# Attention round in a new order, probabilities by query block, sums over whole units, pool product in a gate group's bank

## What was changed

Probabilities of a unit lie at the columns of their query blocks (`pc = q0 * 128`) instead of packed from column 0, so the masked corner and the bias move with them, and the unit without a corner becomes the fifth of the round. The row sums of a unit are one pair of products over all 512 columns, with `ones_bf` as the weights; where a unit has halo blocks (tile A, first half), they go by segment, with `hfl`, a bf16 copy of the core's halo flag. `Vt` holds V alone, and its eviction is one ScalarE instruction instead of two. The pool product becomes two 64-column products side by side, writes the bank that the next gate group will use and does not advance the rotation. The round's issue order is new: the product of the previous round's last unit, two score products, the division, four gate chunks, and so on.

```diff
-            vview = Vt[:, vs, :].rearrange("p (a c) -> p a c", c=192)
-            vheads = Vt[:, vs, :].rearrange("p (a t d) -> p a t d", t=3, d=64)[:, :, 0:3:2, :]
-            bview = bank_ap(b).rearrange("p (a e d) -> p a e d", a=4, e=2)
-            P.op("act", (lambda e: e.activation(out=vheads, in_=bview, func=AF.Copy)),
+            P.op("act", (lambda e: e.activation(out=Vt[:, vs, :], in_=bank_ap(b), func=AF.Copy)),
                 reads=[B_bank[b]], writes=[B_v[vs]])
-            src = ones64 if full else hflagt
-            P.op("act", (lambda e: e.activation(
-                out=vview[:, :, 64:128], in_=src.unsqueeze(1).to_broadcast([128, 4, 64]), func=AF.Copy)),
-                reads=[B_cc], writes=[B_v[vs]])
...
-            mm_group(bank_ap(b), [(ring[:, sl, g * 128:(g + 1) * 128], MX[:, g, cols])],
-                     [B_mx[g], B_ring[sl]], b)
+
+            def fn(t):
+                ins = None
+                for e in range(2):
+                    w0 = g * 128 + 64 * e
+                    ins = t.matmul(ps[64 * e:64 * e + 64, b * 512:(b + 1) * 512], ring[:, sl, w0:w0 + 64], MX[:, g, cols],
+                                   start=True, stop=True)
+                return ins
+            P.op("pe", fn, reads=[B_mx[g], B_ring[sl]], writes=[B_bank[b]])
...
-        UNITS = [([(-1, 0, 4)], (0, 128, 128), True),
-                 ([(0, 0, 4)], (0, 256, 0), False),
-                 ([(1, 1, 3), (-4, 0, 1)], (0, 256, 0), True),
-                 ([(2, 2, 2), (-3, 0, 2)], (0, 256, 0), True),
-                 ([(3, 3, 1), (-2, 0, 3)], (0, 128, 0), True)]
+        UNITS = [([(-1, 0, 4)], (0, 128, 128), 448),
+                 ([(1, 1, 3), (-4, 0, 1)], (128, 256, 0), 64),
+                 ([(2, 2, 2), (-3, 0, 2)], (256, 256, 0), 192),
+                 ([(3, 3, 1), (-2, 0, 3)], (384, 128, 0), 320),
+                 ([(0, 0, 4)], (0, 256, 0), None)]
...
                 def fn(t):
                     ins = None
-                    pc = 0
+                    for c0, c1, flag in sums:
+                        for e in range(2):
+                            ins = t.matmul(ps[64 * e:64 * e + 64, OB[1] * 512 + c0:OB[1] * 512 + c1],
+                                           hfl[:] if flag else ones_bf[:, 0:64], pap[:, e * 512 + c0:e * 512 + c1],
+                                           start=(u == 0), stop=(u == 4), skip_group_check=True)
                     for (dj, q0, nq) in segs:
                         vs = (base + dj) % KT_BLOCKS
-                        n = nq * 128
-                        for half in range(2):
-                            for e in range(2):
-                                l0 = p * 192 + (64 if half else 128 * e)
-                                ins = t.matmul(ps[64 * e:64 * e + 64, (OB[half] * 512 + q0 * 128):(OB[half] * 512 + q0 * 128 + n)],
-                                               Vt[:, vs, l0:l0 + 64], pap[:, e * 512 + pc:e * 512 + pc + n],
-                                               start=(u == 0), stop=(u == 4), skip_group_check=True)
-                        pc += n
+                        c0, c1 = q0 * 128, (q0 + nq) * 128
+                        for e in range(2):
+                            l0 = p * 128 + 64 * e
+                            ins = t.matmul(ps[64 * e:64 * e + 64, OB[0] * 512 + c0:OB[0] * 512 + c1],
+                                           Vt[:, vs, l0:l0 + 64], pap[:, e * 512 + c0:e * 512 + c1],
+                                           start=(u == 0), stop=(u == 4), skip_group_check=True)
                     return ins
...
-                    pool_w(slw, g, s, DB[nxt("dense", 2)])
+                    pool_w(slw, g, s, DB[rot["dense"]])
             for i in range(0, n, 5):
-                if not i:
-                    d(1)
+                if i:
+                    issue_PV(i - 1)
                 else:
-                    pool_one()
+                    d(2)
                 issue_S(i)
+                issue_S(i + 1)
                 tick()
-                if i:
-                    issue_zero(i - 1)
-                    d(1)
-                    issue_PV(i - 2)
-                    issue_PV(i - 1)
-                issue_S(i + 1)
-                issue_zero(i)
-                tick()
-                d(2)
-                issue_S(i + 2)
                 if divide:
                     divide.pop(0)()
+                issue_zero(i)
+                d(4)
+                tick()
+                issue_S(i + 2)
+                issue_PV(i)
                 issue_zero(i + 1)
-                d(4)
-                issue_PV(i)
                 issue_S(i + 3)
+                issue_PV(i + 1)
                 issue_zero(i + 2)
                 tick()
                 d(1)
-                issue_PV(i + 1)
                 issue_S(i + 4)
+                issue_PV(i + 2)
                 issue_zero(i + 3)
-                issue_PV(i + 2)
                 tick()
-                if i == n - 5:
-                    pool_one()
+                d(3)
+                pool_one()
+                if i < n - 5:
+                    issue_PV(i + 3)
+                tick()
```

More of the change, by code:

```diff
@@ L26 @@
 KT_BLOCKS = 12
-VROW = 768
+VROW = 512
 SLOT_SIZES = {}
@@ L208, in build_nc @@
         Vt = sb("Vt", [128, KT_BLOCKS, VROW], BF16)
+        hfl = sb("hfl", [128, 64], BF16)
         biasT = sb("biasT", [128, 8, 256], F32)
@@ L227, in build_nc @@
         hflagt = cct[:, 320:384]
-        ones64 = cct[:, 384:448]
         ASUB = NJ * 512
@@ L287, in build_nc @@
         B_cc = Buf("cc")
+        B_hfl = Buf("hfl")
         B_g32 = Buf("g32")
@@ L760, in w_in_phase @@
                 sl = load_slot("INV")
+                P.op("act", lambda e: e.activation(out=hfl[:], in_=hflagt, func=AF.Copy), reads=[B_cc], writes=[B_hfl])
                 for tb in range(4):
@@ L920, in fn @@
                     ins = None
-                    pc = 0
                     for (dj, q0, nq) in segs:
+                        pc = q0 * 128
                         col = ((base + dj) % KT_BLOCKS) * 128
@@ L944, in issue_zero @@
                 pi = state[i]
-                if UNITS[units[i][2]][2]:
-                    zap = P_aps[pi].rearrange("p (e t) -> p e t", e=2)[0:64, :, 448:512]
+                z = UNITS[units[i][2]][2]
+                if z is not None:
+                    zap = P_aps[pi].rearrange("p (e t) -> p e t", e=2)[0:64, :, z:z + 64]
                     P.op("dve", lambda e: e.memset(zap, 0.0), writes=[B_P[pi]])
@@ L954, in issue_PV @@
                 pap = P_aps[pi]
+                flags = [base + dj < 4 for dj, _, _ in segs]
+                if any(flags):
+                    sums = [(q0 * 128, (q0 + nq) * 128, f) for (_, q0, nq), f in zip(segs, flags)]
+                else:
+                    sums = [(0, 512, False)]
                 def fn(t):
                     ins = None
-                    pc = 0
+                    for c0, c1, flag in sums:
[3 more added lines that the diff above has]
+                                           start=(u == 0), stop=(u == 4), skip_group_check=True)
                     for (dj, q0, nq) in segs:
                         vs = (base + dj) % KT_BLOCKS
-                        n = nq * 128
-                        for half in range(2):
-                            for e in range(2):
-                                l0 = p * 192 + (64 if half else 128 * e)
-                                ins = t.matmul(ps[64 * e:64 * e + 64, (OB[half] * 512 + q0 * 128):(OB[half] * 512 + q0 * 128 + n)],
-                                               Vt[:, vs, l0:l0 + 64], pap[:, e * 512 + pc:e * 512 + pc + n],
-                                               start=(u == 0), stop=(u == 4), skip_group_check=True)
-                        pc += n
+                        c0, c1 = q0 * 128, (q0 + nq) * 128
[4 more added lines that the diff above has]
+                                           start=(u == 0), stop=(u == 4), skip_group_check=True)
                     return ins
-                P.op("pe", fn, reads=[B_P[pi]] + [B_v[(base + dj) % KT_BLOCKS] for dj, _, _ in segs],
+                P.op("pe", fn, reads=[B_P[pi], B_ones, B_hfl] + [B_v[(base + dj) % KT_BLOCKS] for dj, _, _ in segs],
                      writes=[B_bank[b] for b in OB])
@@ L1024, in attention @@
                 d(1)
-                issue_PV(i + 1)
                 issue_S(i + 4)
+                issue_PV(i + 2)
                 issue_zero(i + 3)
-                issue_PV(i + 2)
                 tick()
-                if i == n - 5:
-                    pool_one()
+                d(3)
[3 more added lines that the diff above has]
+                tick()
             assert not dense and not pw
-            issue_zero(n - 1)
             rot["bank"] = 0
```

## What the kernel has to compute

```python
def pool_mixer(u, pool_w, pool_scale):       # 4 groups of 128 channels, windows 2/4/8/16
    ...
    y = jnp.einsum('bsgc,gcd->bsgd', mixed, pool_w).reshape(b, s, POOL_WIDTH)
    return y * pool_scale

def chunk_attention(q, k, v, rel_bias):      # 8 heads of 64, chunk 64, own chunk + 8 before it
    ...
    scores = jnp.einsum('bnqhd,bnkhd->bhnqk', qc, kb).astype(jnp.float32) * (HEAD_DIM ** -0.5)
    scores = scores + bias[None, :, None]
    scores = jnp.where(valid[None, None, :, None, :], scores, jnp.finfo(jnp.float32).min)
    p = jax.nn.softmax(scores, axis=-1).astype(v.dtype)
    out = jnp.einsum('bhnqk,bnkhd->bnqhd', p, vb)
    ...
gates = jax.nn.sigmoid(h @ w_gate[l] + b_gate[l]).reshape(b, s, N_BRANCHES, d)
merged = gates[:, :, 0] * y_pool + gates[:, :, 1] * y_attn
```

## Baseline

| | before |
|---|---|
| time, median of 3 (lowest to highest) | 1511.02 us (1510.79 to 1511.25) |
| profiled execution: its time, its span on the slowest core | 1518.19 us, 1516.6 us |
| busy: PE / VectorE / ScalarE | 1488.8 (98%) / 541.0 (36%) / 463.1 (31%) us |
| chain that ended last: PE / DMA / VectorE / ScalarE | 94% / 3% / 1% / 1% |
| of it, lines L878 / L965 / L927 | 4% / 2% / 2% |
| bias add L935, mean of 80 | 588 ns |
| exponential L939, mean | 1022 ns |
| ScalarE busy in 1150 to 1160 us / 1160 to 1170 us, inside tile B's attention | 6.70 / 8.10 us of 10 |
| VectorE busy there | 6.17 / 6.43 us of 10 |

### One profiled run, no edit

How to read it: one execution, slowest core, us unless ns; L and a number is a source line. 1 busy time by engine, 2 the same in 40 slices (tenths; PEclk the granted TensorE clock), 3 DMA queues, 4 the chain that set the end, 5 groups by cost and what they waited for, 6 DMA issues and landing times.

```text
span 1516.6 us, 20636 instructions; the slowest of 8 cores (1506.4 to 1516.6 us)
## 1 busy us (share of the span) xinstructions
PE 1488.8 (98%) x7598; PEld 673.4 (44%) x7598; DVE 541.0 (36%) x872; ACT 463.1 (31%) x696; POOL 66.3 (4%) x129
## 2 busy tenths in 40 slices
PE   6999999999999999999999999999999999999997
PEld 2444444444444444444444444444444444444444
DVE  2313324112526554213335311124626555111124
ACT  3313112211357634113122311112358534111112
POOL 0000000000000000000000000000000000000000
PEclk9999999999999999999999999999999999999999
DMA  9863346998640454543364993344530643442333
GB/s 196 190 107 53 58 86 103 192 175 141 104 81 2 75 93 96 102 80 67 51 133 78 185 215 59 55 76 84 86 57 2 102 83 66 84 73 50 61 54 112
DMA packets 32482, 142.89 MB, mean 94 GB/s; under 512 B 2816, under 2 KB 5248, under 8 KB 21888
## 3 DMA queue, kind: packets, MB, share of 16 engines
q0 software_dynamic: 18000, 115.09, 45.5%
q1 hardware_dynamic: 14384, 26.48, 5.7%
HBM read 248.25 MB, written 8.39 MB: 169 GB/s over the span
## 4 chain that ended last, share of the span: by engine, by line
PE 94%; DMA 3%; DVE 1%; ACT 1%; issue 1%; DVEq 0%; SPq 0%; ACTq 0%; POOLq 0%
PE ps L400 80%; PE ps L388 5%; PE ps L878 4%; PE ps L965 2%; PE ps L927 2%; DMA xs<-xT 2%; DMA ring<-wst 1%; PE ps L456 1%; PE ps L433 0%; DVE hs L505 0%; DVE ftmp L460 0%; DVE xs L662 0%; ACT L499 0%; ACT ftmp L939 0%; DVE ps L935 0%
## 5 line engine op out<-in xcount | busy, mean ns | idle before, releaser
L400 PE MATMUL ps<-hs,ring 128*128 128x512 bf16 x3672 | 807.4, 381 | 0.6 <-DMA ring<-wst 0.6
L400 PEld LDWEIGHTS ps<-hs,ring 128*128 128x128 bf16 x3672 | 360.3, 98 | 437.6 <-issue 14.4
L400 PE MATMUL ps<-areg,ring 128*128 128x512 bf16 (+1 forms) x2004 | 436.2, 373 | 0.0
L585 DVE TENSOR_TENSOR areg<-ftmp,ps 128x512 bf16<-128x512 f32 x198 | 135.8, 688 | 524.0 <-PE ps L400 488.0
L400 PEld LDWEIGHTS ps<-areg,ring 128*128 128x128 bf16 x2004 | 196.0, 98 | 221.8 <-issue 3.8
L583 ACT ACTIVATE ftmp<-ps 128x512 f32<-128x512 f32 x198 | 118.2, 597 | 508.6 <-PE ps L400 495.7
L318 POOL DMA_DIRECT2D ring<-wst x125 | 66.1, 530 | 1390.6 <-PE ps L400 1165.9
L599 DVE SCALAR_TENSOR_TENSOR xs<-ps,xs 128x512 f32<-128x512 f32 x69 | 47.6, 690 | 165.8 <-PE ps L400 139.4
L445 ACT ACTIVATE sqt<-xs 128x512 bf16<-128x512 f32 x56 | 35.2, 629 | 216.8 <-DVE xs L599 216.8
L935 DVE TENSOR_TENSOR ps<-ps,biasT 128x512 f32<-128x512 f32 (+1 forms) x80 | 46.9, 588 | 87.5 <-PE ps L927 87.5
L505 DVE SCALAR_TENSOR_TENSOR hs<-xs,cvt,rtmp 128x512 bf16<-128x512 f32 x80 | 54.6, 746 | 36.2 <-ACT rtmp L501 36.2
(11 more groups left out here) (84 smaller groups left out, 622.6 us busy)
## 6 DMA issues: line engine op xcount, KB each, us to landing
ring<-wst POOLq DMA_DIRECT2D x81, 1024.0 KB, 10.3
ring<-wst POOLq DMA_DIRECT2D x40, 704.0 KB, 7.5
xs<-xT SPq DMA_DIRECT2D x3, 2048.0 KB, 25.3
outT<-xs SPq DMA_DIRECT2D x12, 512.0 KB, 24.5
areg<-xT SPq DMA_DIRECT2D x3, 1536.0 KB, 15.7
xs<-xT SPq DMA_DIRECT2D x8, 512.0 KB, 12.9
outT<-xs SPq DMA_DIRECT2D x8, 256.0 KB, 2.8
ring<-wst POOLq DMA_DIRECT2D x2, 512.0 KB, 9.6
```

Source lines behind the costliest of these rows:

```text
L400: ins = t.matmul(out_ap, l, r, start=(i == 0), stop=(i == n - 1))
L585: P.op("dve", (lambda e, bu=bu, ti=ti, j=j: e.tensor_tensor(out=a_ap(j, s), in0=ftmp[:, ti, :], in1=bank_ap(bu), op=ALU.mult)), reads=[B_t ...
```

## On the chip

New time over old: 1.0032, so close to no change.

| | before | after |
|---|---|---|
| time, median of 7 runs | 1510.98 us | 1516.1 us |
| ratio after / before | | 1.0032 (95% interval 1.0022 to 1.0042) |
| span of the profiled execution, slowest core | 1516.6 us | 1514.3 us |
| PE / VectorE / ScalarE busy | 1488.8 / 541.0 / 463.1 us | 1475.8 / 542.7 / 456.5 us |
| chain that ended last: PE / VectorE / ScalarE | 94% / 1% / 1% | 91% / 2% / 2% |

The account below looks back on a forecast made before the run. The prediction took TensorE to bound the attention stage: a round falls from 8.36 to about 7.9 us, waits of at most 0.5 us eat most, leaving 0.1 to 0.2 us net, 2.5 us in all: 1508.5 us, range 1502.5 to 1514.

Parts of the forecast that it names:

- TensorE alone would need about 7.9 us a round: Attention round: fewer changes of form and fewer pieces cut TensorE's 8.36 us to about 7.9, some 7 us over sixteen rounds.
- the 0.1 us that fewer pieces were to give: Whole-unit sums in each attention round: fewer pieces were to save TensorE perhaps 0.1 us.
- a change between row-tiled and column-tiled work at 0.1 us: TensorE in attention: each change costs about 0.1 us; eleven a round become eight, giving back about 0.35 us.
- The logarithm, the reciprocal and the first exponential make the third score product wait 0.2 us: Round's start on ScalarE: 0.70, 0.54 and 1.02 us; probabilities ready about 3.0 us in, third score product wanted at 2.9.
- Waits of 0.2 us at each of the next three steps: TensorE after the round's division, with VectorE's work queued before the second unit's zeroing: at most 0.5 us in all.
- The pool product's bank: Bank the pool product writes in each round: the prediction named no wait for it.
- The first round of each tile keeps all of the saving: First attention round of each tile: no division stands before it, so none of its saving is lost to waits.
- The other side: VectorE's copy and zeroing add 0.3 us more waiting per round than summed; kernel 1515 us; chance of slower 0.23.

## Afterwards

### Why the prediction was wrong

The kernel took 1516.1 us against 1511.0 before; a gain of 2.5 us to 1508.5 us was predicted. The main cause: in the new issue order TensorE waits at three places of every round, 0.27 us before the third score product, 0.36 us before the second unit's product with the probabilities, and 0.24 us before the pool product, 0.87 us in all. The old round held 0.17 us of waiting and 8.19 us of work, the new one has 7.86 us of work: the new order took away 0.33 us of work and 0.17 us of waiting and added 0.87 us, and a regular round went from 8.36 to 8.73 us. The step that failed is the prediction's sum of the waits, at most 0.5 us a round. With the new data forms in the old order the time was that of the kernel before (ratio 0.9996, 0.9985 to 1.0007), so the order, not the forms, made the loss.

- *TensorE alone would need about 7.9 us a round, 0.45 us less than the 8.36 us in which it is busy without a gap.* The 7.9 us is right, in part by luck. The round after less its three waits is 8.73 - 0.87 = 7.86 us; with the three waits taken away the round was 8.30 us with one new wait of 0.43 us, which gives 7.87 us. But the old round was not without a gap: 0.17 us of it was a wait for the last unit's zeroing, which the modelled ends of the products before it cover in the profile. Work fell by 0.33 us, about what three changes between row-tiled and column-tiled work cost; the 0.1 us that fewer pieces were to give is not seen. The prediction priced a change between row-tiled and column-tiled work at 0.1 us: a score pair of 512 columns is followed by the next product after 0.32 us, a gate pair by its like after 0.22 us. The Trainium skill, "TensorEngine Tiling (Array Packing)", Key Properties, says that changing the tiling mode drains the engine; the trace agrees, at about 0.1 us a change.
- *The logarithm, the reciprocal and the first exponential make the third score product wait 0.2 us.* Right in kind, a little small: 0.27 us; with logarithm and reciprocal left out it went, and the kernel took 0.9995 of the time before. The first exponential ended as forecast, 2.95 us after the start of the last product of the old pair (1160.25 to 1163.20 us in the trace), but the score product started only 0.26 us behind it.
- *Waits of 0.2 us at each of the next three steps, at most 0.5 us in all.* This sum failed: 0.87 us was measured. Nor does it add up by itself, since three waits of 0.2 us make 0.6 us, and either figure is more than the 0.45 us that was to be saved, so that a net gain of 0.1 to 0.2 us does not follow. The next score product did not wait at all, and the second unit's product waited 0.36 us instead of 0.2: its zeroing stands behind the third unit's bias add in VectorE's list, so the product starts 1.52 to 1.56 us behind the third score product, in the kernel after as with logarithm and reciprocal left out or with the gate copy halved.
- *The pool product's bank.* Not in the sum, a wait put at nothing. The bank that the next gate group will use is the one that the last finished gate group has just left; its copy by VectorE ended 0.14 us before the pool product could start. With the copy halved, 0.24 us a round and about 3.3 us of the kernel came back.
- *The first round of each tile keeps all of the saving.* Wrong: counted from the starts in tile B it too waited, 0.33 us for the zeroing and 0.35 us for the pool product's bank.
- *The other side: 0.3 us more waiting a round by VectorE's copy and zeroing, 1515 us.* That is nearly what happened, and it was priced as the less likely case.

What lay deeper, and was not seen: the kernel before already waited for the chain of score product, bias add, exponential and zeroing, 0.17 us a round before the last unit's product. With the new forms in the old order, in either sequence of units, this wait was 0.21 us, and the kernel did not gain. With all three waits of the new order removed a fourth opened, 0.43 us before the fifth score product, since the score banks hold only two units at a time. With one gate chunk moved to fill two of the waits, a wait of 0.50 us opened before the last unit's product, and the kernel stayed at 1.0022 of the time before. The new order starts the five score products within 5.2 us of a round and none in the 3.5 us that follow, where the old one spread them over 7.2 us; that this bunching makes the waits was not tested apart. The Trainium skill, "TensorEngine Tiling (Array Packing)", PSUM Bottleneck, says that tiling speeds up TensorE but not the evacuation of PSUM. No run here changes the tiling alone; what they show is that TensorE's part of a round became shorter while a full-width bias add stayed at about 0.70 us and an exponential at 1.02 us.

Open: one round in tile A and three in tile B are longer than the regular one, 8.84 to 9.16 us; in one of them the gate copy starts late and the second unit's product waits 0.7 us. With logarithm and reciprocal left out the same four rounds took 8.44 to 8.56 us, so these have a part in it. What holds the copy there was not settled.

### What to carry to other kernels

Where a profile shows an engine busy without a gap, compare the starts of its instructions with the time that the same work takes elsewhere before counting a saving: here 0.17 us of waiting a round was hidden, and less work for TensorE in the old order brought the round only from 8.36 to 8.30 us. Lay out a new issue order step by step for every engine, and for each buffer compare the work between two uses with the turnaround of its chain: for a score bank 2.65 us in the run where the product waited for it. A write into a bank that has just been finished has to wait for the copy out of it, however short the writing is.

### What the runs showed of the hardware

- A score product that waited for an exponential started 0.26 us behind its end (1163.20 to 1163.46). A product with probabilities that waited started 0.14 to 0.15 us behind what it waited for, whether column-form work stood before it (1160.29 to 1160.44 in the run with the chunk moved) or a score product (1164.88 to 1165.02 in the kernel after). So the 0.1 us of a change of form looks paid after the wait on the way to a score product and hidden in it on the way back; why the two differ is open.
- The idle time that the profile shows before a product understates the wait by the modelled tail of the one before: 0.20 us shown where the start came 0.27 us later, none shown before the pool product, which came 0.24 us later, and none in the kernel before where the last unit's product came 0.17 us later.
